# State-space steps: the next step's turns are rounded ahead of the last unit's weight splits and the gate copies

## What was changed

ScalarE's call `turns(n)`, which rounds the turns of step n, stood at the top of step n, behind the last weight split of step n-1 and, where a round of gates ended there, behind its two gate copies and their store. It now stands in step n-1, behind that step's sines (and the GELU's tanh, where there is one) and ahead of the last unit's split and the gate copies. `turns(n)` waits there as before for the state of step n-2. The arithmetic is the same.

```diff
             turns(0)
             trig(0)
             for m in range(STEPS):
-                if m:
-                    turns(m)
                 if m % 2 == 0 and m > 3:
                     gelu_square(m // 2 - 2)
                 gates_until(units_by(m) - 1)
                 if m:
                     trig(m)
                 if m % 2 == 0 and m > 3:
                     gelu(m // 2 - 2)
+                if m + 1 < STEPS:
+                    turns(m + 1)
                 gates_until(units_by(m))
```

## The program it belongs to

```python
proj = hn @ w_in[i]                      # ssm_in, ssm_gate, pool_gate, pool_in
mag, ang = jnp.exp(lam_re * dt), lam_im * dt
ab_re, ab_im = mag * jnp.cos(ang), mag * jnp.sin(ang)
bu_re = jnp.einsum('blgc,gnc->blgn', u32, bb_re)     # bu_im alike
_, _, s_re, s_im = lax.associative_scan(_scan_combine, (a_re_t, a_im_t, bu_re, bu_im), axis=1)
y = einsum(s_re, c_re) - einsum(s_im, c_im) + d_skip * u32
g = jax.nn.gelu(y)
```

## The kernel as it stood

| | us |
|---|---|
| median of three runs | 2681.31 |
| profiled execution, its own time | 2678.18 |
| its span in the trace | 2676.4 |
| PE busy in the span | 2589.6 (97%) |
| DVE busy | 1407.2 (53%) |
| ACT busy | 939.1 (35%) |
| POOL busy | 1173.3 (44%) |
| state-space stretch, 1880 to 2105: PE / DVE / ACT busy | 218.48 / 198.54 / 121.52 of 225 |

### Its profile

How to read it: one execution, slowest core, us unless ns; L and a number is a source line. 1 busy time by engine, 2 the same in 40 slices (tenths; PEclk the granted TensorE clock), 3 DMA queues, 4 the chain that set the end, 5 groups by cost and what they waited for, 6 DMA issues and landing times. The chain is left out here.

```text
span 2676.4 us, 34744 instructions
## 1 busy us (share of the span) xinstructions
PE 2589.6 (97%) x12578; PEld 2084.7 (78%) x12578; DVE 1407.2 (53%) x1962; ACT 939.1 (35%) x1898; POOL 1173.3 (44%) x860
## 2 busy tenths in 40 slices
PE   8999999999999899999999999989999999999996
PEld 6787887877788678788788778868777778788885
DVE  6453136549622845313653963286799995211534
ACT  5233224226422423322432642241465443322321
POOL 6552453442344355245345234435333456455542
PEclk9999999999999999999999999999999999999998
DMA  5342342241433244234224143324322423432331
GB/s 184 100 126 70 94 126 71 78 124 41 165 99 97 78 135 130 71 87 131 66 77 124 48 159 102 94 93 152 102 87 87 144 77 118 158 97 93 102 96 76
DMA packets 253114, 278.24 MB, mean 104 GB/s; under 512 B 22848, under 2 KB 239552, under 8 KB 250560
## 3 DMA queue, kind: packets, MB, share of 16 engines
q1 hardware_dynamic: 247424, 231.77, 29.3%
q10 hardware_dynamic: 5568, 44.80, 4.2%
HBM read 246.13 MB, written 20.97 MB: 100 GB/s over the span
## 5 line engine op out<-in xcount | busy, mean ns | idle before, releaser
L578 POOL TENSOR_TENSOR w_lo<-w_raw,w_hi 128x512 fp32r<-128x512 f32 x856 | 1173.1, 1394 | 1461.7 <-ACT w_hi L591 1461.2
L1829 PE MATMUL gemm_ps<-act_hi,w_hi 128*128 128x512 f32 x2720 | 1077.7, 396 | 48.2 <-DVE act_lo L1037 36.7
L1831 PE MATMUL gemm_ps<-act_hi,w_lo 128*128 128x512 f32 x2720 | 1061.8, 390 | 0.0
L1830 PE MATMUL gemm_ps<-act_lo,w_hi 128*128 128x512 f32 x2720 | 1061.2, 390 | 0.0
L591 ACT CAST w_hi<-w_raw 128x512 fp32r<-128x512 f32 x856 | 486.5, 618 | 1263.5 <-PE gemm_ps L1831 1067.9
L1829 PEld LDWEIGHTS gemm_ps<-act_hi,w_hi 128*128 128x128 f32 x2720 | 511.7, 188 | 178.2 <-issue 50.7
L1831 PEld LDWEIGHTS gemm_ps<-act_hi,w_lo 128*128 128x128 f32 x2720 | 511.7, 188 | 108.6
L1830 PEld LDWEIGHTS gemm_ps<-act_lo,w_hi 128*128 128x128 f32 x2720 | 512.2, 188 | 103.5 <-issue 1.4
L1029 DVE TENSOR_TENSOR tiles<-gemm_ps,rstd 128x512 f32<-128x512 f32 (+1 forms) x50 | 34.1, 690 | 266.6 <-PE gemm_ps L1831 262.8
L1440 DVE COPY tiles<-gemm_ps 128x512 f32 x28 | 19.4, 692 | 179.0 <-PE gemm_ps L1831 178.5
L1774 DVE TENSOR_TENSOR tiles<-gemm_ps,att 128x512 f32<-128x512 f32 x16 | 11.0, 690 | 140.0 <-PE gemm_ps L1831 140.0
(11 more groups left out here) (398 smaller groups left out, 3027.0 us busy)
## 6 DMA issues: line engine op xcount, KB each, us to landing
w_raw<-in_w_in_dram SPq DMA_DIRECT2D x248, 512.0 KB
w_raw<-in_w_out_dram SPq DMA_DIRECT2D x96, 512.0 KB
w_raw<-in_w_ple_gate_dram SPq DMA_DIRECT2D x32, 512.0 KB
att<-tiles SPq DMA_DIRECT2D x136, 64.0 KB, 2.0
gate_scratch<-att ACTq DMA_DIRECT2D x16, 512.0 KB, 2.7
x_scratch<-tiles ACTq DMA_DIRECT2D x4, 2048.0 KB, 7.5
att<-x_scratch ACTq DMA_DIRECT2D x2, 4096.0 KB, 13.2
w_raw<-in_w_glu_dram SPq DMA_DIRECT2D x32, 256.0 KB
```

The lines of the kernel that those rows point to most:

```text
L578: ins = pool.tensor_tensor(w_lo[:, s, k], w_raw[:, s, k], w_hi[:, s, k].bitcast(F32), ALU.subtract)
L1829: pe.matmul(ps, left_hi, right_hi, start=first, stop=False, skip_group_check=True)
L1830: pe.matmul(ps, left_hi, right_lo, start=False, stop=False, skip_group_check=True)
L1831: return pe.matmul(ps, left_lo, right_hi, start=False, stop=last, skip_group_check=True)
```

## Timing with the edit

Change in run time: -0.17%.

The changed kernel takes 2677.32 us (median of 22 runs, 2674.72 to 2678.39), the kernel before 2681.32 us (22 runs, 2679.34 to 2683.70): a ratio of 0.9983, 95% interval 0.9977 to 0.9989, or 4.0 us less. The profiled execution took 2677.29 us, with a span of 2675.5.

What follows compares the result with a forecast made beforehand. The prediction took TensorE to run weight units almost without a break, stopping only at the output products for VectorE's state. Removed waits and late gate banks gave 2681.3 - 7.5 + 3.7 = 2677.5 us, range 2672.5 to 2682.

Steps and rivals of the forecast that it cites:

- The wait that goes: At the output products in the state-space steps: TensorE's seven waits for VectorE's state, about 1.1 us each, go, gaining 7.5 us.
- The part given back at the gate banks: At gate rounds copied out in the loop: later copies make TensorE wait some 0.5 us in each of seven, 3.7 us.
- Its state is done up to 1.8 us earlier: VectorE in the even steps: it has the turns before it asks, so its state is ready up to 1.8 us sooner.
- The later splits should cost nothing, as the ring is four units deep: ScalarE's weight splits, moved back behind the turns: no cost expected, because the ring is four units deep.
- the low end of the range: Whole kernel: 2672.5 us, the case where TensorE's wait for the gate bank is hidden.
- The sum: Whole kernel: 2681.3 - 7.5 + 3.7 = 2677.5 us, a gain of 0.14%.

Runs made afterwards that it cites:

- the first four experiments: Even steps' turns alone early, 2676.61 us; odd steps' alone, 2680.74; on the change: gate copies ahead of last split, 2680.69; short subtractions, 2676.70.

## Afterwards

### Why the prediction was right in its time, and where two of its steps missed

The main cause: in the kernel before, TensorE waited ahead of the output products of nearly every pair of steps for VectorE's state, and VectorE was late because it waited 1.8 to 1.9 us for the turns of the even steps, which ScalarE rounded only behind the last weight split and the gate copies. With those turns ahead of both, the gap between starts at the output products fell from 1.40 to 0.32 us (from 0.81 in the first), 7.0 us in all; TensorE's new waits for the gate copies took 2.2 us of it back. The kernel went from 2681.32 to 2677.32 us. With the even steps' turns alone moved it took 2676.61 us against 2680.63; with the odd steps' alone 2680.74, no change. The half that VectorE waited for is the cause.

**The wait that goes: right.** About 7.5 us was forecast, seven waits of 1.1 us. It was 7.0 us: six were 1.08, the first only 0.49.

**The part given back at the gate banks: the mechanism was right and the term mis-sized.** "TensorE will wait some 0.5 us for the bank, in each of the seven rounds", 3.7 us (a round is four weight units, copied out of `gemm_ps` together), measured 2.2: 0.54 us once, 0.34 five times, nothing once. The step took the delay for the whole length of the turns less ScalarE's idle time, 0.65 us (0.64 by the rows that it used), and took one round for all seven. Counted from TensorE's last weight matmul of the unit, the split started 0.48 us later before (1962.33 against 1961.85) and 0.93 after (1964.15 against 1963.22), so it moved by 0.45: back to back, the turns started 0.10 us before the recorded end of the cosine, and the split 0.09 us before that of the turns. The first two rounds were unlike the other five: no function table had been loaded ahead of their sines, a load that takes 1.28 us in the others, and ScalarE had been idle for 2.48 us, not 1.21. In the second the turns fitted into that time, with 0.74 us to spare. In the first they would have, but the wait for VectorE's state had moved along with them and held them for 1.38 us; this gave the 0.54. The forecast had put that wait at nothing. With GpSimd's subtractions cut short the turns did not wait there, and the gap was 0.54 us as before the change. That the bank was what TensorE waited for is shown: with the gate copies put ahead of the split the gap between starts was 0.54 or 0.55 us in every round, as before the change.

**"Its state is done up to 1.8 us earlier": missed, at no cost here.** Against TensorE's last weight matmul of the step before, the state was done 14.40 us later before the change (1976.25 against 1961.85) and 13.42 after (1976.64 against 1963.22): 1.0 us earlier, not 1.8. The earlier angles (the remainders that VectorE takes of the turns) ran into GpSimd's subtraction: the first operation took 1.39 us instead of 0.48 and ended 0.29 us after the subtraction did. The Trainium skill, "SBUF — State Buffer", section "Who interferes with whom", says that a VectorE instruction with two SBUF inputs contends with a GpSimd instruction that reads SBUF, while one with at most one SBUF input does not, outside its 2-port modes; this trace agrees, as VectorE's operations with one operand in PSUM kept 0.69 us under the same subtraction. The 1.0 us was enough, just: the state was done at 1976.64, and TensorE's last matmul ahead of the products started at 1976.66, with the products behind it at 1976.98. It was enough with the help of the bank wait: before the change the products started 0.11 us after the state's end (1976.25 to 1976.36), so without the 0.34 us by which the gate bank held TensorE back they would still have waited some 0.1 us, an estimate from these rows. With the subtractions cut to an eighth the angles were fast again and the time was 2676.70 us, no different.

**"The later splits should cost nothing, as the ring is four units deep": right for TensorE's weights, incomplete for the kernel.** After the change TensorE's matmuls waited only for the gate copies in this stretch, not for weights. But a split also sets when GpSimd subtracts, and so what VectorE meets. With the gate copies ahead of the split, meant to win back the bank wait, the subtractions held two of each four angle operations (3.73 us for the four), the wait at the output products returned (1.45 us) and the kernel took 2680.69 us, as before the change. With short subtractions the same order gave 2675.00 us. So the low end of the range, 2672.5 us with the bank wait hidden (the forecast's own terms give 2681.3 - 7.5 = 2673.8), was not to be had by that reorder alone.

**The sum** of 2677.5 us met 2677.32, with both terms taken too large: -7.5 + 3.7 against -7.0 + 2.2. The forecast net was 3.8 us and the trace's 4.7, so that the time came out within 0.2 us is in part luck. The trace's net and the timed 4.0 us both lie within the interval of the ratio (3 to 6 us); what remains between them is not settled. The two profiled executions differ by only 0.9 us in their spans (2676.4 and 2675.5), although the loop is 5.0 us shorter: ahead of the loop, where both kernels do the same, the changed one came 2.5 us later (1881.45 against 1878.98 at the loop's first weight matmul), and behind it 1.6 us were lost. Both losses go with stretches at a lower granted clock, told in the last section; that these account for all of the 2.5 us is not shown.

### What to carry to other kernels

When work is moved up in an in-order engine, price it twice: by the wait of the one who gets its result sooner, and by the slack of what it now stands ahead of, here a PSUM bank that TensorE opened again 0.2 us after the copy out of it, the hand-over included. Then see what the consumer's work will now overlap with: VectorE operations with two SBUF operands started under a GpSimd subtraction lost nearly half of the 1.8 us won (state 1.0 us earlier) or, with the gate copies ahead of the split, all of it. Of a group of moves, move the half whose wait ends last and leave the other: the odd steps' turns brought nothing.

### What the runs showed of the hardware

Of four VectorE operations of 0.48 us, the first started 0.14 us ahead of two GpSimd subtractions of about 1.29 us each, the second took 1.52 us and the third 1.39, ending 0.29 and 0.28 us after the first and the second subtraction; the other two kept 0.47 to 0.48. So each subtraction held one operation, the four took 3.73 us together, and the two subtractions 2.92 instead of 2.53. Cut to 32 columns, the subtractions left the four at 1.79 to 1.86.

Some 180 us behind the last output products, TensorE pauses for 3.0 us for VectorE (L1774) in both kernels. Behind that pause the granted clock stayed at 1.00, its 2.4 GHz level, in the profiled executions of the kernel before and of the one with the odd steps' turns alone, and dropped for some us in the other five; in the changed kernel it was 0.50, the 1.2 GHz level, from 2303 to 2306 us. The columns are the stretch, its length, the busy time of PE, PEld, DVE, ACT and POOL, the granted clock, DMA share and GB/s. First the kernel before, then the changed one:

```profile
2301.90:2305.90 4.00, 1.23 (x5) 1.05 (x6) 2.48 (x4) 1.13 (x3) 2.21 (x2) 1.00 0.18 54
2305.90:2309.90 4.00, 4.00 (x19) 3.32 (x18) 0.00 (x0) 0.00 (x0) 0.00 (x0) 1.00 0.25 83
```

```profile
2299.40:2303.40 4.00, 1.23 (x5) 1.00 (x6) 2.48 (x4) 1.12 (x3) 2.20 (x2) 0.94 0.17 42
2303.40:2307.40 4.00, 4.00 (x13) 3.18 (x12) 0.00 (x0) 0.00 (x0) 0.00 (x0) 0.64 0.29 95
```

In the second row 13 matmuls ran where 19 did. From the last output products to the end of the span it is 554.5 us without the drop (2121.92 to 2676.4) and 556.1 with it (2119.41 to 2675.5), 1.6 us. The drop can't be what made the changed kernel faster, as it costs time and lies in the faster kernel. The kernel with the copies ahead of the split had it too in its profile and took the time of before in its timed runs. Whether this drop comes by the change or by chance was not tried.

Another drop lies ahead of the loop, behind 4 us in which the matmuls were busy for 2.07 to 2.08 us: in the changed kernel the clock was mostly at its 1.2 GHz level, 0.57 in the mean of these 4 us. First the kernel before, then the changed one:

```profile
920.00:924.00 4.00, 4.00 (x19) 3.34 (x18) 3.96 (x7) 1.96 (x4) 0.00 (x0) 1.00 0.00 0
```

```profile
920.00:924.00 4.00, 4.00 (x13) 3.13 (x12) 3.93 (x7) 1.62 (x3) 0.00 (x0) 0.57 0.00 0
```

The change touches nothing up to there. Runs of one and the same kernel differ in this way: of the timed runs of the kernel before that stand beside the first four experiments, those with a mean granted clock of 0.991 took 2681.62 to 2686.07 us and those with 0.993 took 2678.15 to 2681.75.
